# Dense rows of U and V in the odd layer's expert stage: two expert tiles in one transfer

**Trace summary.** The page is one execution under the profiler, slowest core; times in us unless marked ns, Lnnn a source line. Parts: engine busy times, 40 slices in busy tenths (PEclk is TensorE's granted clock), DMA queues, the critical chain, the costliest instruction groups (busy, mean ns, idle before and its releaser), DMA issues. The chain is left out here.

```text
span 4707.2 us, 60948 instructions
## 1 busy us (share of the span) xinstructions
PE 4118.2 (87%) x22852; PEld 3258.7 (69%) x22852; DVE 3104.3 (66%) x6368; ACT 1387.8 (29%) x2699; POOL 1735.5 (37%) x1319
## 2 busy tenths in 40 slices
PE   6977698889999899999898897767889898998887
PEld 5865587776666566666666683546778787887766
DVE  3135873588889776897666733583688777665555
ACT  3115532336775111111000022421437662211000
POOL 0000000242276566666655300000443655655542
PEclk9989898899999999999999997968999999999998
DMA  5120201547799999999999910061578999999996
GB/s 189 55 82 1 76 5 43 171 147 285 279 405 402 394 395 407 397 370 407 380 391 390 325 31 21 15 129 68 167 289 299 403 378 391 408 408 392 390 380 251
DMA packets 457031, 1225.39 MB, mean 260 GB/s; under 512 B 48910, under 2 KB 180740, under 8 KB 452900
## 3 DMA queue, kind: packets, MB, share of 16 engines
q0 software_dynamic: 184320, 671.17, 36.8%
q1 hardware_dynamic: 267976, 541.84, 31.8%
q10 hardware_dynamic: 4444, 8.48, 0.5%
HBM read 1141.17 MB, written 80.18 MB: 259 GB/s over the span
## 5 line engine op out<-in xcount | busy, mean ns | idle before, releaser
L2451 PE MATMUL banks<-acts,v_rows 128*128 128x256 f32 (+2 forms) x5120 | 1174.1, 385 | 101.2 <-DVE acts L2642 101.0
L2416 PE MATMUL banks<-held,u_t 128*128 128x384 f32 (+1 forms) x4096 | 1189.7, 439 | 0.0
L2451 PEld LDWEIGHTS banks<-acts,v_rows 128*128 128x128 f32 x5120 | 887.3, 194 | 298.0 <-issue 80.4
L2393 POOL DMA_INDIRECT rows<-peer_u,small x640 | 795.8, 1243 | 677.9 <-DVE small L2646 492.6
L2393 POOL DMA_INDIRECT rows<-peer_v,small x640 | 793.4, 1240 | 606.3 <-DVE row_sums L2659 266.6
L2416 PEld LDWEIGHTS banks<-held,u_t 128*128 128x128 f32 x4096 | 769.3, 194 | 287.1 <-issue 6.4
L2646 DVE CUSTOM_DVE_ANT_0 rows<-rows,held 128x1024 f32<-128x1024 f32 x640 | 764.2, 1220 | 154.3 <-DMA rows<-peer_u,small 151.4
L2642 DVE TENSOR_TENSOR acts<-acts,union 128x384 f32<-128x384 f32 (+1 forms) x256 | 125.4, 490 | 463.0 <-DMA acts<-activations 269.2
L2659 DVE SCALAR_TENSOR_TENSOR row_sums<-rows,small,row_sums 128x1024 f32<-128x1024 f32 x315 | 402.7, 1278 | 24.5 <-DMA rows<-peer_v,small 24.3
L2502 ACT COPY u_t<-banks 128x512 f32<-128x512 f32 x512 | 299.5, 585 | 389.9 <-PE banks L2408 386.6
L2659 DVE SCALAR_TENSOR_TENSOR held<-rows,small,held 128x1024 f32<-128x1024 f32 x315 | 403.3, 1280 | 16.9 <-DMA rows<-peer_v,small 16.4
(11 more groups left out here) (477 smaller groups left out, 5510.7 us busy)
## 6 DMA issues: line engine op xcount, KB each, us to landing
u_raw<-peer_u SPq DMA_DIRECT2D x256, 512.0 KB
v_rows<-peer_v SPq DMA_DIRECT2D x256, 512.0 KB, 8.1
gate_table<-union SPq DMA_DIRECT2D x20, 2048.0 KB, 11.7
peer_wq_in<-peer_wq SPq DMA_DIRECT2D x32, 1024.0 KB, 5.4
union<-gate_table SPq DMA_DIRECT2D x8, 3072.0 KB, 29.2
ada_ring<-ada_w SPq DMA_DIRECT2D x32, 512.0 KB, 4.6
union<-gate_table SPq DMA_DIRECT2D x8, 2048.0 KB, 22.4
y_t<-ev_w_in SPq DMA_DIRECT2D x13, 1024.0 KB, 5.3
```

The lines of the kernel that those rows point to most:

```text
L2393: pool.indirect_dma_start(out=ring[:, s % ROW_RING, :], out_offset=None, in_=rows_of[kind], in_offset=bass.IndirectOffsetOnAxis(ap=expert[ ...
L2416: last = nc.tensor.matmul(acts_bank(i), u_t[:, i % 2, k * P:(k + 1) * P], h[:, k], start=(k == 0), stop=(k == DK - 1))
L2451: last = nc.tensor.matmul(ps[:, lo:hi], v[:, j % V_ROWS, m * P:(m + 1) * P], acts[:, slot, from_:from_ + hi - lo], start=(j == 0 and lo % ...
```

**Old kernel.**

| what | us |
| --- | --- |
| median of three runs | 4705.95 |
| span of the profiled execution | 4707.2 |
| TensorE matmul busy | 4118.2 (87%) |
| VectorE busy | 3104.3 (66%) |
| odd layer's dense tiles: first load of U in sight to last mixing | about 3500 to 4668 |

**Task.**

```python
PEER_HEADS, PEER_KEYS, PEER_TOPK = 8, 128, 16
def block(hb):                                  # 128 tokens
    ...                                         # scores, top-k: eidx (128, 8, 16), gw = softmax
    a = jnp.einsum('thkd,td->thk', u_tab[eidx], hb)
    w = (jax.nn.gelu(a.astype(jnp.float32), approximate=False) * gw).astype(hb.dtype)
    return jnp.einsum('thk,thkd->td', w, v_tab[eidx])
```

**Modification.** In the odd layer (`layer` 1) `PACK` is 2: one transfer loads the rows of two consecutive expert tiles, 8 KB in a piece for each partition instead of 4 KB, into two neighbouring slots, with one semaphore for the pair. `u_raw` has four slots instead of three, `v_rows` four as before. A load of U waits for the transposition of the second tile of the pair that held its slots, a load of V for the mixing of that pair's second tile. In the even layer `PACK` is 1 and all is as before.

```diff
-        u_raw = a.sb("u_raw", [P, U_ROWS, D])
+        PACK = 2 if layer else 1
+        U_SLOTS = U_ROWS + PACK - 1
+        u_raw = a.sb("u_raw", [P, U_SLOTS, D])
...
-        u_loaded = [a.sem(f"u_loaded{r}") for r in range(U_ROWS)]
-        v_loaded = [a.sem(f"v_loaded{r}") for r in range(V_ROWS)]
+        u_loaded = [a.sem(f"u_loaded{r}") for r in range(U_SLOTS // PACK)]
+        v_loaded = [a.sem(f"v_loaded{r}") for r in range(V_ROWS // PACK)]
...
             def load(i):
-                if i >= U_ROWS:
-                    sp.wait_ge(turned, 2 * (i - U_ROWS) + 2)
-                r = i % U_ROWS
-                sp.dma_start(u_raw[:, r:r + 1], u_rows[:, i:i + 1, :]).then_inc(u_loaded[r], 16)
+
+                if i % PACK:
+                    return
+                if i >= U_SLOTS:
+                    sp.wait_ge(turned, 2 * (i + PACK - 1 - U_SLOTS) + 2)
+                r = i % U_SLOTS
+                sp.dma_start(u_raw[:, r:r + PACK], u_rows[:, i:i + PACK, :]).then_inc(u_loaded[r // PACK], 16)
...
-                if j >= V_ROWS:
-                    sp.wait_ge(y_done, j - V_ROWS + 1)
-                sp.dma_start(v[:, j % V_ROWS:j % V_ROWS + 1], v_rows[:, c % KEYS:c % KEYS + 1, :])\
-                    .then_inc(v_loaded[j % V_ROWS], 16)
+                if j % PACK == 0:
+                    if j >= V_ROWS:
+                        sp.wait_ge(y_done, j + PACK - V_ROWS)
+                    r, e = j % V_ROWS, c % KEYS
+                    sp.dma_start(v[:, r:r + PACK], v_rows[:, e:e + PACK, :]).then_inc(v_loaded[r // PACK], 16)
...
-            for i in range(U_ROWS):
+            for i in range(U_SLOTS):
                 load(i)
             for i in range(KEYS):
-                if U_ROWS <= i + U_ROWS - 1 < KEYS and i:
+                if U_SLOTS <= i + U_ROWS - 1 < KEYS and i:
                     load(i + U_ROWS - 1)
...
-                    pe.wait_ge(u_loaded[i % U_ROWS], 16 * (i // U_ROWS + 1))
+                    pe.wait_ge(u_loaded[i % U_SLOTS // PACK], 16 * (i // U_SLOTS + 1))
...
-                    last = nc.tensor.transpose(ps[:, to:to + P], u_raw[:, i % U_ROWS, c:c + P], g.ident[:])
+                    last = nc.tensor.transpose(ps[:, to:to + P], u_raw[:, i % U_SLOTS, c:c + P], g.ident[:])
...
-                    pe.wait_ge(v_loaded[j % V_ROWS], 16 * (j // V_ROWS + 1))
+                    pe.wait_ge(v_loaded[j % V_ROWS // PACK], 16 * (j // V_ROWS + 1))
```

**Predicted.** The prediction took the DMA engines to bound the odd layer's expert stage, with dense transfers late. Longer pieces -10, U's fourth slot -5 and V's lost lead +4 gave -11 us: 4695 us, range 4668 to 4722.

**Effect.** Slower: a run takes 1.1% more time than it did.

| kernel | median us | runs |
| --- | --- | --- |
| before (the run beside the changed kernel added) | 4709.89 | 4705.56 to 4716.69 |
| after | 4761.89 | 4755.61 to 4762.61 |

The ratio is 1.0107, 95% interval 1.0094 to 1.0121: 52 us slower. The profiled execution of the changed kernel took 4761.89 us (span 4760.0).

What follows compares the result with a forecast made beforehand.

Steps and rivals of the forecast that it cites:

- the charge of 4 us for V's lead: Odd layer's mixing: V's pair and activations behind it, asked for with two tiles left instead of three, cost 4 us.
- The forecast's way to the other side: Last stretch: 0.9 us lost in each of 40 V pairs, 8 KB pieces no faster: 4737 us; chance of slower 0.24.
- The pace: Odd layer's expert stage: DMA engines set the pace, share 1.03 from 4100 to 4200 us, 0.98 from 4330 us.
- The gain of 10 us from longer pieces: Dense U and V: pieces of twice the length save 3.5%, 12 us of 333, about 10 where DMA is full.
- The gain of 5 us from U's fourth slot: U's transposes: each pair's second tile asked for one tile earlier recovers perhaps 5 us of U's waiting.

**Why the prediction was wrong.**

The forecast was 4695 us; measured were 4761.89 us, 52 us over the kernel before.

**The main cause.** Stored activations arrive late in the last stretch, where the odd layer only mixes. They are issued by SyncE behind V, in one order, and had no wait of their own: V's wait for a free slot held them too. With V in pairs that wait is for a pair, so the even tile's activations are asked for when two tiles are left to mix and not three. They land a median of 9.5 us after their issue, and two tiles are about 7 us of mixing. VectorE then idles about 10 us once in every four tiles (214.6 us in 22 waits, before 156.8 us in 63), and it also frees the row buffers of the gathers. Behind it TensorE and GpSimd stop, and the DMA engines fall from 0.98 to 0.88 of the stretch. The stretch grew from 373.5 to 429.5 us.

That is shown from both sides. With V left in pairs of 8 KB at the late moment, and only the even tile's activations asked for one tile earlier, the kernel took 4712.79 us (ratio 1.0010). With U and V as before the change and only the activations asked for in pairs, it took 4745.63 us (1.0071). The remaining third of the loss needs V's pair as well: two transfers of V that come together ahead of the activations, or a later V; which of the two was not tried.

**The step that failed: the charge of 4 us for V's lead.** The forecast saw that V's pair "and the activations behind it" are asked for with two tiles left to mix and not three, and charged 4 us without a working. By its own figures three tiles of mixing (10.8 us) cover V's landing of 9.6 us, and two (7.2 us) do not. It set V's landing against TensorE's mixing and left out VectorE, which had waited 157 us for the activations before the change. In place of the 4 us, the late activations cost 34 us where they alone were late, and 49 us came back where they alone were repaired. V's own late moment seems to cost something too: with the activations repaired, the weight loads wait for V 27 times, 71 us, in place of 4 times, 42 us, and that kernel (4712.79 us) is 15 us slower than the changed one with six slots for V (4697.74 us), where neither is asked for late. The forecast's way to the other side, a part of V's lost lead showing in each of the 40 pairs, had the right place, but it named V and not the activations, and its price was too small: 56 us over 40 pairs is 1.4 us a pair, not 0.9, and it came as one stall for every two pairs.

**The pace.** The forecast took the DMA engines to set the pace of the whole expert stage. While U is loaded that did not hold where TensorE is full, 100.00 of 100 us from 4100 to 4200 us: the dense queue needed 3.3% less of the DMA engines' time per byte there, and from the first transposition of U to the last the kernel took 836.1 us, before the change 835.6. The trace's row of these matmuls, with their first and last start, before and then after:

```profile
L2408 PE MATMUL banks<-ident,u_raw x1024: 272/273/477, 3456.5 to 4292.1; 128*128 128x128 f32 x171
```

```profile
L2414 PE MATMUL banks<-ident,u_raw x1024: 272/273/477, 3453.5 to 4289.6; 128*128 128x128 f32 x171
```

In the last stretch the DMA engines were full before (0.98) and in the changed kernel with six slots for V (0.99), but not in the changed one (0.88): there a round of issue, landing and mixing of about 20.5 us for four tiles sets the pace (16 rounds from 4364.5 to 4692.2 us). What a byte costs matters little in such a round. Cutting V's pair into pieces of 4 KB at the same moment gave 4766.66 us, 5 us more.

**The gain of 10 us from longer pieces.** The price per byte was about right, the place was not. From 4070 to 4250 us the queue of the dense transfers moved 28.33 MB in 39.8% of the DMA engines' time before and 28.40 MB in 38.6% after, 3.3% less per byte; the forecast had 3.5%. That the two agree is partly luck. The forecast worked from one slice at 434 GB/s, from 4300 to 4309 us, in which only the last microsecond stands out: there the DMA view has 659 GB/s, because it counts a piece where it starts and x_t's first pieces start there. The next slice, mostly x_t, has 397. A better row for x_t's pieces of 24 KB is the dense queue's from 4309 to 4318 us, 2.95 MB in 77.1% of the engines' time: 425 GB/s if the engines did nothing else, against 395 and 409 by the same working from the two rows below.

Where TensorE is full, the cheaper byte bought no time, as said. With six slots for V, so that nothing is asked for late, pieces of 8 KB against 4 KB are worth about 24 us in all (4697.74 and 4719.57 us, ratios 0.9967 and 1.0018). By one trace of each, 10.5 us of that lie in the last stretch (359.0 and 369.5 us). Another 10 us lie in U's part (835.9 and 846.0 us), which took 835.6 us in the kernel before with pieces of 4 KB, so the piece alone does not explain those; they go with U's pairs of 4 KB transfers under one wait, which no run tried by itself. Even the 10.5 us are more than 3.3% of the 104 us that the last 80 tiles of V take at 403 GB/s, 3.4 us; where the rest comes from stays open. In the changed kernel nothing of it shows in the time. The DMA view's row of the dense queue, 4070 to 4250 us, before and then after (packets, MB, share of the 16 engines' time):

```profile
q1 hardware_dynamic: 8707, 28.33, 39.8%
```

```profile
q1 hardware_dynamic: 5403, 28.40, 38.6%
```

**The gain of 5 us from U's fourth slot.** It did not come. TensorE's matmuls waited for U 43.2 us from 3500 to 3944 us in the changed kernel, 40.9 before. With U in pairs and V as before the kernel took 4709.50 us, ratio 1.0002, and U's part 833.7 us, before 835.6. (The layer's first load of U is issued at 3450.8 us, so a count from 3500 misses the first of these waits.)

The Trainium skill ("DMA: Bandwidth & Descriptors", section "Measured") advises batching transfers to 1 MiB or more, beside a table of loads issued from GpSimd. The pairs here, issued by SyncE, are that size, and the trace agrees with the direction by the 3.3% above; the time went the other way, since the size was paid for with lead.

The Trainium skill ("Perfetto Trace Analysis", section "Optimization Strategy") says that the same gap, repeating on the engine that should be saturated, can mean too few buffers for the next tile. Here the gap repeated about every 20.5 us; two more slots of V (with a wait of their own for the activations) ended it, but so did an earlier issue with no buffer added.

**What to carry to other kernels.**

Merging two transfers into one merges their waits, and all that stands behind them in the same queue waits along: look at what else is issued there and give it a wait of its own, on its own buffer. Price a lost tile of lead at the engine that waits for the data already, by its landing time against the work left in hand (9.5 us against two tiles of 3.5 us). Where larger pieces come with an added pair of slots instead, so that the lead is kept, they paid: 4697.74 us, against 4709.92 for the kernel before. And a cheaper byte buys nothing in a stretch where TensorE is full: U's part took 835.6 us before and 836.1 after.

**What the runs showed of the hardware.**

TensorE's clock makes a stall cost more than its idle time. In the windows view of the changed kernel the granted clock is 1.00 up to 4453.3 us; TensorE then idles 4 us, and the clock is 0.50, the level of 1.2 GHz, from 4457.3 to beyond 4462 us, with 6 matmuls in 2 us where 10 fit later (full again from 4464).

```profile
4450.00:4453.30 3.30, 3.25 (x16) 2.52 (x14) 0.00 (x0) 0.00 (x0) 0.00 (x0) 1.00 0.98 353
4453.30:4457.30 4.00, 0.00 (x0) 0.00 (x0) 0.51 (x2) 0.00 (x0) 0.00 (x0) 0.77 1.03 374
4457.30:4460.00 2.70, 2.64 (x6) 2.19 (x7) 2.70 (x4) 0.00 (x0) 1.32 (x1) 0.50 0.84 337
4460.00:4462.00 2.00, 2.00 (x6) 1.59 (x5) 2.00 (x2) 0.00 (x0) 1.64 (x2) 0.50 0.49 107
...
4464.00:4467.00 3.00, 3.00 (x16) 2.64 (x15) 2.59 (x3) 0.00 (x0) 2.39 (x3) 1.00 0.96 291
```

With about twenty stalls by the waits view, the last stretch's matmuls took 350.8 us in place of 315.0, at a clock of 0.85 in place of 0.94. The price varies: with V's pair cut into pieces of 4 KB, 21 stalls of 94.9 us in all went with a clock of 0.90, and the matmuls took 338.6 us. With the activations repaired, where the waits for V average 2.6 us, the clock of the last stretch was 0.93 and they took 319.4 us.
